# Norm statistics summed into columns over the tokens, and four of the last layer norm's chunks centred on GpSimd

## The diff under test

The mean square, and in a layer norm the mean too, are now summed straight into four columns of 128 tokens: the data is the stationary operand and the constant column moves. The row, its turning and the row's operations on VectorE and ScalarE go. In a layer norm VectorE no longer waits for the row's variance before it centres chunks 0 and 1, and centres chunk 2 ahead of the reciprocal. In the last layer norm TensorE makes the mean tile a second time in another bank, ScalarE copies it to SBUF, and GpSimd, done with the weights by then, centres chunks 4 to 7. The declarations of the semaphores are cut from the diff.

```diff
@@ -279,8 +279,10 @@
         one_avg = kc2[:, K2["avg"]:K2["avg"] + 1]
         avg = one_avg.to_broadcast([P, P])
         avg_first = kc2[:, K2["avg0"]:K2["avg0"] + 1].to_broadcast([P, P])
-        eps_of = lambda k: kc2[0:1, K2["eps"] + k:K2["eps"] + k + 1]
-        root_row = tmp[2][0:1, :]
+        eps_of = lambda k: kc2[:, K2["eps"] + k:K2["eps"] + k + 1]
+        mean_col, msq_col = ps[:, 5, 0:NTB], ps[:, 4, 0:NTB]
+        mean_sq, var_col, sd_col = var[:, :, 1], var[:, :, 0], sdv[:, :, 0]
+        mean_copy, LAST_OWN = pes[0], 4
 
         def pcol(name, layer, j):
             c = COL[name, layer] + j
@@ -563,6 +569,9 @@
                     load_high(s, i)
                     low_half(s - 1, i)
             low_half(RING - 1, N_UNITS // RING - 1)
+            pool.wait_ge(mean_copied, 1)
+            for c in range(LAST_OWN, NC_):
+                nc.gpsimd.tensor_tensor(x[:, c, :], x[:, c, :], mean_copy[:, :], ALU.subtract).then_inc(last_centered, 1)
 
 
         @block.tensor
@@ -977,16 +986,18 @@
                     q.tile += 1
                 q.unit += 1 if 3 in js else 0
 
-            def factor_from_row(pneed=None):
+            def column_mean(out_col, parts):
+
+                for tb in range(NTB):
+                    for k, part in enumerate(parts):
+                        last = nc.tensor.matmul(out_col[:, tb:tb + 1], part[:, tb * P:(tb + 1) * P], one_avg,
+                                                start=k == 0, stop=k == len(parts) - 1)
+                return last
+
+            def spread_factor(pneed=None):
 
                 if pneed is not None:
                     embed(pneed, [0])
-                q.root += 1
-                pe.wait_ge(row_rooted, q.root)
-                for tb in range(NTB):
-                    last = nc.tensor.matmul(ps[:, 5, tb:tb + 1], root_row[:, tb * P:(tb + 1) * P], ones[0:1, :],
-                                            start=True, stop=True)
-                last.then_inc(sum_done, 1)
                 pe.wait_ge(rs_ready, q.norm + 1)
                 spread(4, wide(0)).then_inc(bc_ready, 1)
                 q.norm += 1
@@ -998,11 +1009,10 @@
             pe.wait_ge(r_ready, q.bca)
             pe.wait_ge(aux_in, 32 + 16 * L)
             pe.wait_ge(sq_used, q.sq + NC_ - 1)
-            nc.tensor.matmul(ps[0:1, 4, :], one_avg, rx[:, :], start=True, stop=False)
             q.sq += NC_
             pe.wait_ge(sq_ready, q.sq)
-            nc.tensor.matmul(ps[0:1, 4, :], one_avg, sq[(q.sq - 1) % 4][:, :], start=False, stop=True).then_inc(sq_used, 1)
-            factor_from_row()
+            column_mean(msq_col, (rx[:, :], sq[(q.sq - 1) % 4][:, :])).then_inc(sq_used, 1)
+            spread_factor()
 
             A, B = (hi[0], lo[0]), (hi[1], lo[1])
             M = (ohi, olo)
@@ -1011,19 +1021,22 @@
                 pe.wait_ge(d_free[BANK[t]], USE[t] + 1)
                 nc.tensor.matmul(shift_by, avg_first, x[:, 0, :], start=True, stop=True).then_inc(shift_ready, 1)
 
-            def layer_norm(pneed=None):
+            def layer_norm(pneed=None, last=False):
                 q.mu += NC_ - 2
                 pe.wait_ge(x_summed, q.mu)
                 nc.tensor.matmul(mean_of, avg, rx[:, :], start=True, stop=False)
                 q.sq += NC_
                 pe.wait_ge(sq_used, q.sq - 1)
-                nc.tensor.matmul(ps[0:1, 4, :], one_avg, tmp[2][:, :], start=True, stop=False)
                 q.x += NC_
                 pe.wait_ge(x_shifted, q.x)
                 nc.tensor.matmul(mean_of, avg, x[:, NC_ - 1, :], start=False, stop=True).then_inc(mean_ready, 1)
+                column_mean(mean_col, (rx[:, :], x[:, NC_ - 1, :])).then_inc(mean_col_made, 1)
                 pe.wait_ge(sq_ready, q.sq)
-                nc.tensor.matmul(ps[0:1, 4, :], one_avg, sq[(q.sq - 1) % 4][:, :], start=False, stop=True).then_inc(sq_used, 1)
-                factor_from_row(pneed)
+                column_mean(msq_col, (tmp[2][:, :], sq[(q.sq - 1) % 4][:, :])).then_inc(sq_used, 1)
+                if last:
+                    nc.tensor.matmul(shift_by, avg, rx[:, :], start=True, stop=False)
+                    nc.tensor.matmul(shift_by, avg, x[:, NC_ - 1, :], start=False, stop=True).then_inc(mean_again, 1)
+                spread_factor(pneed)
 
             for l in range(L):
                 need = q.chunk
@@ -1103,7 +1116,7 @@
                         dense(3, B, NC_, fneed, NC_ - 2)
                         first_mean(q.tile - 3)
                         dense(5, B, NC_)
-                layer_norm()
+                layer_norm(last=l == L - 1)
             assert q.unit == N_UNITS, (q.unit, N_UNITS)
 
 
@@ -1592,16 +1605,12 @@
                     else:
                         residual(lambda c: add_square(c, NC_ - 1) if c < NC_ - 1 else None)
 
-            def factor_from_row():
-
-                q.sums += 1
-                dve.wait_ge(sum_done, q.sums)
-                V.reciprocal(rst[:, :, 0], ps[:, 5, 0:4]).then_inc(rs_ready, 1)
-                q.norm += 1
-                dve.wait_ge(bc_ready, q.norm)
-
             q.sq += 1
-            factor_from_row()
+            q.root += 1
+            dve.wait_ge(sd_made, q.root)
+            V.reciprocal(rst[:, :, 0], sd_col).then_inc(rs_ready, 1)
+            q.norm += 1
+            dve.wait_ge(bc_ready, q.norm)
             produce(NC_, lambda c, o: V.scalar_tensor_tensor(out=o, in0=x[:, c, :], scalar=pcol("final", 0, c), in1=ps[:, 4, :],
                                                              op0=ALU.mult, op1=ALU.mult),
                     (hi[0], lo[0]), where=lambda i, k: x[:, i, :])
@@ -1639,16 +1648,19 @@
                         dve.wait_ge(sq_ready, q.sq)
                     V.tensor_tensor(x[:, c, :], x[:, c, :], mean_of, ALU.subtract).then_inc(x_centered, 1)
 
-                dve.wait_ge(row_squared, q.mean)
-                dve.wait_ge(sq_used, q.sq)
-                V.tensor_tensor(rx[0:1, :], ps[0:1, 4, :], rx[0:1, :], ALU.subtract).then_inc(row_var, 1)
+                own = LAST_OWN if last else NC_
+                dve.wait_ge(mean_ready, q.mean)
                 for c in (0, 1):
                     center(c)
-                q.sums += 1
-                dve.wait_ge(sum_done, q.sums)
-                V.reciprocal(rst[:, :, 0], ps[:, 5, 0:4]).then_inc(rs_ready, 1)
+                dve.wait_ge(mean_squared, q.mean)
+                dve.wait_ge(sq_used, q.sq)
+                V.tensor_tensor(var_col, msq_col, mean_sq, ALU.subtract).then_inc(var_made, 1)
+                center(2)
+                q.root += 1
+                dve.wait_ge(sd_made, q.root)
+                V.reciprocal(rst[:, :, 0], sd_col).then_inc(rs_ready, 1)
                 q.norm += 1
-                for c in (2, 3, 4):
+                for c in (3,) if last else (3, 4):
                     center(c)
                 dve.wait_ge(bc_ready, q.norm)
                 v0 = q.val
@@ -1658,7 +1670,10 @@
                             dve.wait_ge(*((o_done, i - 1) if last else (lo_ready, q.chunk)))
                             if not last:
                                 dve.wait_ge(x_back, q.back + i - 1)
-                        dve.wait_ge(x_centered, x0 + i + 1)
+                        if i < own:
+                            dve.wait_ge(x_centered, x0 + i + 1)
+                        else:
+                            dve.wait_ge(last_centered, i - own + 1)
                         V.scalar_tensor_tensor(out=tmp[(v0 + i) % 2][:, :], in0=x[:, i, :], scalar=pcol(g_, l, i),
                                                in1=ps[:, 4, :], op0=ALU.mult, op1=ALU.mult).then_inc(val_ready, 1)
                         q.val += 1
@@ -1667,7 +1682,7 @@
                         V.scalar_tensor_tensor(out=A[1][:, i - 1, :], in0=tmp[(v0 + i - 1) % 2][:, :], scalar=pcol(b_, l, i - 1),
                                                in1=A[0][:, i - 1, :].bitcast(F32), op0=ALU.add, op1=ALU.subtract).then_inc(lo_ready, 1)
                         q.chunk += 1
-                    if i in (0, 3, 4):
+                    if i in (0, 3, 4) and not last:
                         center({0: 5, 3: 6, 4: 7}[i])
                 if not last:
                     q.back += NC_
@@ -1867,9 +1882,9 @@
 
                 A_(spare, ident[0:1, 0:1], ACT.Sqrt)
 
-            def row_root(k, row):
-
-                A_(root_row, row, ACT.Sqrt, bias=eps_of(k)).then_inc(row_rooted, 1)
+            def column_root(k, mean_square):
+
+                A_(sd_col, mean_square, ACT.Sqrt, bias=eps_of(k)).then_inc(sd_made, 1)
 
             def tile_ready(last=True):
                 if last:
@@ -2081,7 +2096,7 @@
                 square(x[:, c, :])
             act.wait_ge(aux_in, 32 + 16 * L)
             act.wait_ge(sq_used, q.sq)
-            row_root(0, ps[0:1, 4, :])
+            column_root(0, msq_col)
             q.norm += 1
             split_high(NC_, (hi[0], lo[0]), where=lambda i, k: x[:, i, :])
 
@@ -2101,10 +2116,13 @@
```

(21 more changed lines are left out.)

## What the kernel has to compute

```python
def rms_norm(x, g):
    xf = x.astype(jnp.float32)
    y = xf * lax.rsqrt(jnp.mean(xf * xf, axis=-1, keepdims=True) + EPS)
    return (y * g.astype(jnp.float32)).astype(x.dtype)

def _layer_norm(x, g, b):
    xf = x.astype(jnp.float32)
    mu = jnp.mean(xf, axis=-1, keepdims=True)
    var = jnp.mean(jnp.square(xf - mu), axis=-1, keepdims=True)
    y = (xf - mu) * lax.rsqrt(var + LN_EPS) * g.astype(jnp.float32) + b.astype(jnp.float32)
    return y.astype(x.dtype)

def second_block(x, p, ...):
    cos, sin = _rope_tables(x.shape[1])
    for i in range(DEPTH):                       # DEPTH = 2
        h = _mixer_sublayer(x, cos, sin, ...)
        x = _layer_norm(DEEPNORM_ALPHA * x + h, ln1_g[i], ln1_b[i])
        mlp = ...
        ple = ...
        x = _layer_norm(DEEPNORM_ALPHA * x + mlp + ple, ln2_g[i], ln2_b[i])
    return x
```

## Where the time went without the edit

| what | value |
|---|---|
| time, median of 3 (lowest to highest) | 2936.36 us (2934.6 to 2937.76) |
| the profiled execution's own time | 2937.29 us |
| span of the profile | 2935.6 us |
| TensorE matmuls, busy | 2872.3 us (98%) |
| VectorE, busy | 1368.2 us (47%) |
| ScalarE, busy | 845.5 us (29%) |
| GpSimd, busy | 1364.7 us (46%) |
| TensorE in the chain that ended last | 68% of the span |
| granted TensorE clock, mean | 0.994 |

### One profiled run, no edit

One profiled execution on the slowest core, in us unless ns is written; L12 is line 12 of the kernel. 1 busy time (PEld: TensorE's weight loads), 2 busy tenths in 40 slices (PEclk: granted clock), 3 DMA queues, 4 the chain that ended last, 5 costly groups with the idle time before them and its releaser, 6 DMA issues.

```text
span 2935.6 us, 40700 instructions
## 1 busy us (share of the span) xinstructions
PE 2872.3 (98%) x14014; PEld 2378.2 (81%) x14014; DVE 1368.2 (47%) x2969; ACT 845.5 (29%) x1901; POOL 1364.7 (46%) x924
## 2 busy tenths in 40 slices
PE   7999999999999999999999999999999999999998
PEld 6777888888778888879888878888798888788886
DVE  6665524265665534354772541112647735411124
ACT  3463302123462211123552231001225532300012
POOL 5313555565214455555233645555352336455553
PEclk9999999999999999999999999999999999999999
DMA  7313555565315565555333746565463336555653
GB/s 271 122 55 133 188 193 193 193 219 190 101 44 180 183 203 191 195 196 181 108 121 132 225 155 208 193 194 193 141 204 108 116 129 223 171 194 187 200 192 109
DMA packets 136520, 494.15 MB, mean 168 GB/s; under 512 B 15280, under 2 KB 15536, under 8 KB 136112
## 3 DMA queue, kind: packets, MB, share of 16 engines
q0 software_dynamic: 66240, 241.20, 25.6%
q1 hardware_dynamic: 68544, 245.40, 24.7%
q10 hardware_dynamic: 1584, 5.46, 0.5%
HBM read 489.91 MB, written 2.10 MB: 168 GB/s over the span
## 4 chain that ended last, share of the span: by engine, by line
PE 68%; DVE 1%; ACT 1%; issue 0%; POOL 0%; DVEq 0%; POOLq 0%; ACTq 0%
PE ps L576 18%; PE ps L578 18%; PE ps L577 18%; PE ps L847 2%; PE ps L604 2%; PE ps L600 2%; PE ps L601 2%; PE ps L839 1%; PE ps L828 1%; PE ps L723 1%; PE ps L725 1%; PE ps L724 1%; PE ps L829 1%; PE ps L1069 0%; DVE tmp L1662 0%
## 5 line engine op out<-in xcount | busy, mean ns | idle before, releaser
L549 POOL TENSOR_TENSOR w_lo<-w_raw,w_hi 128x1024 fp32r<-128x1024 f32 x460 | 1107.8, 2408 | 99.9 <-DMA w_hi<-weights 90.2
L576 PE MATMUL ps<-hi,w_hi 128*128 128x512 f32 x2920 | 1151.6, 394 | 1.2 <-POOL w_lo L549 1.1
L578 PE MATMUL ps<-lo,w_hi 128*128 128x512 f32 x2920 | 1140.8, 391 | 0.0
L577 PE MATMUL ps<-hi,w_lo 128*128 128x512 f32 x2920 | 1140.6, 391 | 0.0
L544 POOL DMA_DIRECT2D w_hi<-weights x460 | 261.2, 568 | 1436.5 <-PE ps L578 1028.0
L576 PEld LDWEIGHTS ps<-hi,w_hi 128*128 128x128 f32 x2920 | 550.3, 188 | 122.3 <-issue 10.8
L578 PEld LDWEIGHTS ps<-lo,w_hi 128*128 128x128 f32 x2920 | 549.8, 188 | 116.3
L577 PEld LDWEIGHTS ps<-hi,w_lo 128*128 128x128 f32 x2920 | 550.2, 188 | 108.0 <-issue 1.0
L2067 ACT ACTIVATE ps<-hb,col 128x512 f32<-128x512 f32 x88 | 68.5, 782 | 381.1 <-DVE hb L1204 381.1
L1810 DVE SCALAR_TENSOR_TENSOR x<-x,ps 128x512 f32<-128x512 f32 x64 | 43.3, 686 | 257.0 <-PE ps L578 194.4
L2215 ACT ACTIVATE sq<-ps 128x512 f32<-128x512 f32 x64 | 38.2, 597 | 380.0 <-PE ps L604 231.0
(11 more groups left out here) (351 smaller groups left out, 3611.0 us busy)
## 6 DMA issues: line engine op xcount, KB each, us to landing
w_raw<-weights SPq DMA_DIRECT2D x460, 512.0 KB, 3.3
w_hi<-weights POOLq DMA_DIRECT2D x460, 512.0 KB, 3.7
x<-xt SPq DMA_DIRECT2D x8, 256.0 KB, 10.0
out<-x SPq DMA_DIRECT2D x8, 256.0 KB, 2.0
kc<-k ACTq DMA_DIRECT2D x1, 1346.0 KB, 6.2
bias<-relb ACTq DMA_DIRECT2D x2, 512.0 KB, 4.9
bias<-relb ACTq DMA_DIRECT2D x1, 1024.0 KB, 5.0
praw<-pt ACTq DMA_DIRECT2D x2, 512.0 KB, 5.7
```

The source lines that it names most:

```text
L549: nc.gpsimd.tensor_tensor(wlo[s][:, :], raw[s][:, :], whi[s][:, :].bitcast(F32), ALU.subtract).then_inc(w_split, 1)
L576: nc.tensor.matmul(out_ap, w[0], xx[0], start=first, stop=False)
L577: nc.tensor.matmul(out_ap, w[1], xx[0], start=False, stop=False)
L578: return nc.tensor.matmul(out_ap, w[0], xx[1], start=False, stop=last)
```

## Measured

Change in run time: +0.17%.

Over 13 runs each, the kernel before took 2939.43 us (median, 2934.6 to 2947.58) and the changed one 2944.37 us (2939.37 to 2950.36). The ratio is 1.0017, 95% interval [1.0009, 1.0025]: the change costs about 5 us. Of these, 3.1 us are the base, as the three runs known ahead of the prediction had given 2936.36 for the kernel before; 4.9 are the change, and 0.6 the saving that was forecast.

What follows compares the result with a forecast made beforehand. TensorE was taken as busy 98% of the span, with only five short norm stretches touched. Gains and costs there summed to within a microsecond of zero, giving 2935.8 us, 8 in 10 between 2932.5 and 2939.0.

Steps and rivals of the forecast that it cites:

- the saving that was forecast: Whole kernel: forecast 2935.8 us against 2936.36 from three earlier runs of the kernel before, 0.6 us saved.
- the price list of the sum: Last layer norm: 16 passes per new column, together about 4.2 us; second mean tile about 1.9; spread 1.16.
- The price of a pass: Last layer norm of the kernel before: eight small passes took 1.05 us, about 0.13 us each.
- The forecast's own counter-case: Column passes cost double and later products shift GpSimd subtractions, 3 us in three norms, 2945 us; slower by over 0.2%: 0.04.
- Its first half: In the norms, the new column passes on TensorE cost double the time forecast for them.
- its second half: Each later start of the products shifts a GpSimd subtraction into VectorE's way, 3 us in each of three norms.
- a cost of 0.3 to 0.5 us: First layer norm of each layer: longer column sums cost this much each, as gap matmuls used to hide the row's trip.
- was to be even: The other inner layer norm, second in the first layer: the change comes out about even.
- +1.3 for the first product: Last layer norm: first product starts near 2926.2 us instead of 2924.85, about 1.3 us later.
- The tail behind it: Last layer norm: last ScalarE step ends 6.9 us after the first product begins, against 8.3 before.
- GpSimd took 4.94 us for four chunks: Last layer norm: GpSimd's centring needs about 1.2 us a chunk and stays ahead of the products.
- Forecast 0.5 us saved: RMS norm: one column sum of 2.1 us replaces a row sum; root and turning (1.05) go; about 0.5 us saved.

## Afterwards

### Why the prediction was wrong

The forecast was 2935.8 us, 2932.5 to 2939.0, from a sum of gains and costs within a microsecond of zero. The change measured 1.0017 [1.0009, 1.0025], 2944.37 against 2939.43 us, and 1.0039 [1.0027, 1.0051] when it was measured again. Of the 8.6 us between forecast and measurement, 3.1 lie in the time of the kernel before, which I took from three runs (2936.36), and 4.9 in the change.

**Main cause.** TensorE's granted clock falls from 2.4 to 1.2 GHz in or just behind the one-column passes of the new sums, and the norm's matmuls that follow run at half speed. In the first layer norm the fall came 2.4 us into the passes. The ten passes left (+1.0 us), the six weight matmuls placed ahead of the spread (2.70 us instead of 1.48) and the spread (1.56 until the next matmul instead of 0.81) make up 3.0 of the 3.1 us by which the first product by the factor comes later than in the same kernel with 128 equal columns in place of one. In the second norm all the passes ran at the full clock, and only the spread behind them at half (2.08 us instead of 1.16). With the width alone changed the clock stayed at 1.00 in the RMS norm and all four layer norms, and the time was 0.9997 [0.9986, 1.0007] of the kernel before, on the chip where the change as it stands gave 1.0039. There the mean granted clock was 0.986 to 0.989 in every execution with one column, 0.990 to 0.995 with 128 and 0.990 to 0.992 before. The fall is not certain in every norm: over the four profiled executions with one-column passes it came in 15 of 16 layer norms, and in none of the four with 128 columns or of the four in the kernel before.

**The step that failed** is the price list of the sum: passes, second mean tile and spread were each priced from a row of a layer norm at the full clock, and the order of work was then summed as if the new passes left the clock as it was. The price of a pass at that clock was nearly right, 0.11 us against my 0.13. A row of the kernel before could have warned me. In its RMS norm eight one-column matmuls, with waits around them, stand ahead of the spread, and there the spread took 1.79 us, not the 1.16 of my list; the granted clock from 1293.07 to 1296.45 was 0.55. With 128 columns, and waits of 1.53 and 0.64 us around the passes, that spread took 1.16. Timeline of the kernel before:

```profile
1293.07 1.79 PE L659 MATMUL ps<-kc,small 128*128 128x128 f32 x8 [0.28 <-DVE small L1599]
```

The forecast's own counter-case was that the passes cost double and that each later start pushes a GpSimd subtraction into VectorE's way, 3 us in each of three norms, 2945 us in all. Its first half came about for part of the passes, but as a fall of the clock that also took the matmuls behind them; its second half did not happen. That 2945 lies next to the measured 2944.37 is luck, since 3.1 us of the latter come from the base. To a time more than 0.2% above the kernel before I had given a chance of 0.04; the first ratio lies below that mark, the second above it.

**Layer norms, point by point.** All distances here run from VectorE's shift of the eighth chunk to its first product by the factor; "wide" is the kernel with 128 columns. For the first norm of each layer I forecast a cost of 0.3 to 0.5 us; the product came 3.3 us later (10.95 against 7.61), and 0.2 later with the wide passes. The second norm of the first layer was to be even: +0.9, with the spread at 2.08 us; wide, +0.1. In the last norm I forecast +1.3 for the first product and measured +2.2 (wide: +0.5). The tail behind it was right: the last ScalarE step ends 6.8 us after the first product, forecast 6.9, before 8.3. GpSimd took 4.94 us for four chunks, 1.24 each, as forecast. At the full clock (wide) this last stage, from the shift to the end of the span, is 17.36 us against 18.36 before, so column sums and GpSimd's centring together are worth 1.0 us there; the share of each was not measured. With the clock fallen the changed kernel ended 0.7 us later than before, and in another execution 3.7.

**RMS norm.** Forecast 0.5 us saved, from VectorE's add into the eighth chunk to the first product. In the four executions with one-column passes it was 0.4, 0.6 and 0.8 saved, and once 0.9 lost, where the clock fell already in the third pair of passes. With the wide passes 1.1 was saved, since the clock no longer falls there as it did in the kernel before.

**Given back.** In the first norm of each layer the product starts 3.3 us later, yet the stage, from this norm's shift of the eighth chunk to the next norm's, is only 1.9 us longer. The same 1.4 to 1.5 us show with wide passes (distance +0.2, stage -1.25). I had feared the reverse, a later start that pushes a GpSimd subtraction into VectorE's way. In the kernel before, the collision was already there. Timeline of its first layer norm:

```profile
1700.84 3.13 DVE L1667 SCALAR_TENSOR_TENSOR lo<-tmp,kc,hi 128x512 fp32r<-128x512 f32 x1
...
1701.00 2.42 POOL L549 TENSOR_TENSOR w_lo<-w_raw,w_hi 128x1024 fp32r<-128x1024 f32 x1
```

and the same pair with wide passes, one chunk further on:

```profile
1702.40 2.43 POOL L555 TENSOR_TENSOR w_lo<-w_raw,w_hi 128x1024 fp32r<-128x1024 f32 x1
...
1703.72 1.66 DVE L1682 SCALAR_TENSOR_TENSOR lo<-tmp,kc,hi 128x512 fp32r<-128x512 f32 x1
```

A VectorE step of 0.75 us, both of whose tile operands lie in SBUF, is stretched to 3.13 us when it starts beside the subtraction, and to 1.66 when it starts 1.3 us into it. The long form stands in the first norm of both layers of the kernel before (3.13 and 3.14) and in none of the five executions with column sums (1.65 to 2.05). In the ten first norms of those executions the time given back, 1.07 to 1.48 us, follows the shortening of this step, 1.09 to 1.49, within 0.05 us each. In the second norm, where no such step is stretched, nothing was given back (distance +0.9, stage +1.0). No run moved the subtraction alone, so the link rests on this agreement and not on an experiment.

**Open.** Why the changed kernel measured 1.0017 once and 1.0039 the other time. The clock fell at other points in other executions (first product of the last norm 9.82 us after the shift in one, 12.79 in another), so the cost of the fall differs from run to run; how much of the difference that makes was not measured. What sets the point of the fall, and why one norm of sixteen escaped it, is open as well.

### What to carry to other kernels

Price a matmul by what it does to TensorE's clock as well as by its own length: a busy share of 100% in the rows did not keep the clock up when each pass moved one column. Where a pass takes no longer with more columns, move more, even equal ones; here 128 cost no more than one (0.11 us a pass) and won back all that the change lost. When an effect is a few microseconds of thousands, measure it between two landmarks close around the changed lines: the start of the first changed norm moved by 11 us between executions, and a stage of 400 us by 5.

### What the runs showed of the hardware

- One-column passes followed each other every 0.11 us with TensorE and its weight loads at 2.39 of 2.39 us busy, and the granted clock fell to 0.50 all the same; passes with 128 columns kept the same pace and the clock stayed at 1.00. With one column it fell in most norms and not in all (15 of 16), after 1.3 us of passes in one and behind all 3.5 us of them in another. The Trainium skill, page "TensorE: Matmul & The Clock Gate", section "What's actually happening", says that the clock follows how busy the array has lately been and has two levels, 1.2 and 2.4 GHz. The trace agrees on the levels (0.50 and 1.00 of 2.4 GHz), and adds that a TensorE that looks fully busy in the rows may still lose the clock.
- A wait of 0.7 us ahead of the passes was not what made the clock fall: with the wait filled by a row sum it fell in three of the four layer norms, and with 128 columns a pass and the wait as it was it fell in none.
- A VectorE step of 0.75 us took 3.13 us beside a GpSimd subtraction of 2.42 us. Both stretched steps shown above end 0.55 us after the subtraction beside them (1703.97 and 1703.42 in the kernel before, 1705.38 and 1704.83 with wide passes). The Trainium skill, page "SBUF — State Buffer", section "SBUF: two separate sides", says that VectorE with two SBUF inputs and GpSimd share a port pair that one of them holds for a whole instruction, the first to start, while the other waits. The trace agrees on the waiting; but in the kernel before, the step that waited stands as starting 0.16 us ahead of the subtraction (starts on GpSimd are rough in the profile).
